# Expert seats two slots apart, another order of ring slots, and down of expert 30 ahead of up of expert 31

**Trace summary.** The page is one execution under the profiler, slowest core; times in us unless marked ns, Lnnn a source line. Parts: engine busy times, 40 slices in busy tenths (PEclk is TensorE's granted clock), DMA queues, the critical chain, the costliest instruction groups (busy, mean ns, idle before and its releaser), DMA issues.

```text
span 1526.2 us, 23043 instructions
## 1 busy us (share of the span) xinstructions
PE 1444.5 (95%) x6797; PEld 1004.7 (66%) x6797; DVE 1213.9 (80%) x1560; ACT 1027.5 (67%) x1337; POOL 290.4 (19%) x110
## 2 busy tenths in 40 slices
PE   6999999999998889999999999999999999999993
PEld 4998999989887655655655665555555555555551
DVE  4665455655654899999999999999989999999982
ACT  4563434334545588887888887788878887878772
POOL 3000000000000003000100103344433434353430
PEclk9999999999998899999999999999999999999997
DMA  9864455645455499999999999999999999999973
GB/s 209 223 160 123 133 138 146 160 137 186 175 184 194 200 403 399 418 420 420 416 418 419 419 415 420 421 419 418 410 420 413 417 411 416 415 414 415 413 303 119
DMA packets 172655, 486.86 MB, mean 319 GB/s; under 512 B 14049, under 2 KB 112417, under 8 KB 122289
## 3 DMA queue, kind: packets, MB, share of 16 engines
q1 hardware_dynamic: 168944, 478.52, 81.8%
q0 software_dynamic: 3376, 6.67, 2.3%
q10 hardware_dynamic: 288, 1.05, 0.2%
HBM read 477.80 MB, written 20.97 MB: 327 GB/s over the span
## 4 chain that ended last, share of the span: by engine, by line
PE 62%; DMA 27%; DVE 5%; issue 3%; ACT 2%; SPq 1%; DVEq 0%; ACTq 0%; POOLq 0%
DMA raw<-in_w_exp_gate_dram 24%; PE bank L1927 9%; PE bank L1948 8%; PE bank L1928 7%; PE bank L1660 6%; PE bank L1662 6%; PE bank L1661 6%; PE bank L1938 3%; DVE lo L436 3%; PE bank L1939 2%; PE bank L1872 2%; PE bank L1870 2%; PE bank L1871 2%; DMA raw<-in_w_exp_down_dram 2%; PE bank L1915 1%
## 5 line engine op out<-in xcount | busy, mean ns | idle before, releaser
L436 DVE TENSOR_TENSOR lo<-raw,hi 128x1024 fp32r<-128x1024 f32 x640 | 739.1, 1217 | 34.9 <-ACT hi L430 31.8
L430 ACT CAST hi<-raw 128x1024 fp32r<-128x1024 f32 x640 | 634.2, 1046 | 160.3 <-DMA raw<-in_w_exp_gate_dram 81.5
L1927 PE MATMUL bank<-hi,xs 128*128 128x512 f32 x1024 | 434.4, 424 | 31.6 <-DVE lo L436 31.6
L1928 PE MATMUL bank<-lo,xs 128*128 128x512 f32 x1024 | 405.5, 396 | 0.0
L394 DVE TENSOR_TENSOR lo<-raw,hi 128x1024 fp32r<-128x1024 f32 x130 | 158.5, 1225 | 186.9 <-ACT hi L386 186.7
L1927 PEld LDWEIGHTS bank<-hi,xs 128*128 128x128 f32 x1024 | 192.8, 188 | 164.2 <-DVE lo L436 124.9
L386 ACT CAST hi<-raw 128x1024 fp32r<-128x1024 f32 x130 | 135.7, 1048 | 180.0 <-PE bank L1662 141.1
L700 POOL DMA_INDIRECT token_sums<-yrow,idx x32 | 155.5, 4861 | 508.4 <-DVE yrow L1534 496.5
L1660 PE MATMUL bank<-uh,hi 128*128 128x272 f32 (+1 forms) x784 | 227.7, 290 | 2.9 <-DVE lo L394 2.9
L1948 PE MATMUL bank<-raw,hf 128*64 128x512 f32 x512 | 226.6, 595 | 0.0
L1661 PE MATMUL bank<-ul,hi 128*128 128x272 f32 (+1 forms) x784 | 224.5, 286 | 0.0
(11 more groups left out here) (314 smaller groups left out, 1192.7 us busy)
## 6 DMA issues: line engine op xcount, KB each, us to landing
raw<-in_w_exp_gate_dram SPq DMA_DIRECT2D x128, 1024.0 KB, 24.5
raw<-in_w_exp_up_dram SPq DMA_DIRECT2D x128, 1024.0 KB, 24.7
raw<-in_w_exp_down_dram SPq DMA_DIRECT2D x128, 1024.0 KB, 23.1
raw<-in_w_in_dram SPq DMA_DIRECT2D x48, 1024.0 KB, 6.2
raw<-in_w_out_dram SPq DMA_DIRECT2D x16, 1024.0 KB, 5.0
resid<-in_x_dram SPq DMA_DIRECT2D x1, 2048.0 KB, 9.1
resid<-in_x_dram POOLq DMA_DIRECT2D x1, 2048.0 KB, 11.2
out_dram<-res SPq DMA_DIRECT2D x4, 512.0 KB, 2.7
```

Source lines behind the costliest of these rows:

```text
L430: act.copy(hi[(u.h0 + s) % SPLIT][:, :], raw[u.slot][:, s * HALF:(s + 1) * HALF]).then_inc(hi_ready, 1)
L436: dve.tensor_tensor(lo[(u.h0 + s) % SPLIT][:, :], raw[u.slot][:, s * HALF:(s + 1) * HALF], hi[(u.h0 + s) % SPLIT][:, :].bitcast(F32), ALU. ...
L1927: pe.matmul(bank[b][:, :], x, part(hi[g], i % 2, 512), start=(q == 0 and i == 0), stop=False)
L1928: ins = pe.matmul(bank[b][:, :], x, part(lo[g], i % 2, 512), start=False, stop=(q == 3 and i == 3))
```

**Starting point.**

| | before |
|---|---|
| median of 3 runs | 1528.24 us (1526.92 to 1528.55) |
| the profiled execution's own time | 1528.2 us |
| its span in the trace | 1526.2 us |
| granted TensorE clock, mean | 0.985 of full speed |
| TensorE matmul busy | 1444.5 us, 95% |
| VectorE busy | 1213.9 us, 80% |
| ScalarE busy | 1027.5 us, 67% |
| DMA | 486.86 MB, mean 319 GB/s |
| chain of waits, by engine | PE 62%, DMA 27%, DVE 5%, issue 3%, ACT 2% |

**Computes.**

```python
def hier_moe(u, w_rg, b_rg, w_re, b_re, w_g, w_u, w_d):     # 4 groups of 8 experts, D_EXPERT 512
    ...                                                     # combine: top-1 group, top-2 experts in it
    for g in range(N_GROUPS):
        hg = jax.nn.silu(jnp.einsum('nd,edf->nef', xt, w_g[g])) * jnp.einsum('nd,edf->nef', xt, w_u[g])
        y = y + jnp.einsum('nef,efd->nd', hg * combine[:, g, :, None].astype(hg.dtype), w_d[g])
```

**Change tried.** It changes three things. The ring's order: units 0 to 8 have nine slots, units 9 and 10 take the slots of units 0 and 1, and the three remaining slots (`LATER`) are first used by units 11, 12 and 13; the `lo` halves of units 0 and 1 are made earlier. The seats: seat number c*32+b of an expert lies in slot 2*b+c, in `xs` and in `pick`. The last step: gate of expert 31, down of expert 30, up of expert 31, down of expert 31, in the loads and on ScalarE, VectorE and TensorE.

```diff
-        RING_ORDER = [(U_EXP + i) % RAW for i in range(RAW)] + list(range(RAW, RING))
+        AT_ONCE = [(U_EXP + i) % RAW for i in range(RAW)] + list(range(RAW, RAW + 3))
+        LATER = list(range(RAW + 3, RING))
+        RING_ORDER = AT_ONCE[2:] + AT_ONCE[:2] + LATER
...
+        END_HALVES = (0, 2, 4, 6, 8, 10, 12, 12, 12, 14, 16, 18)
+        def end_unit(j, n):
+            return expert_unit_at(8 + j - PER, X0 + FIRST_HALVES + END_HALVES[j] - STEP_HALVES, n, STEP_HALVES * n)
...
+        def seats_apart(rows):
+            return rows.rearrange("p k (b c) -> p k b c", c=2)
+        def in_turn(seats):
+            return seats.rearrange("p k (c b) -> p k b c", c=2)
...
@@ SyncE: the last step and the first loads
+                n = E * r + E - 1
+                for j in range(PER):
+                    if j >= 8 + SPLIT_DOWN:
+                        sp.wait_ge(native_used, 2 * (n - 2) + j - 9)
+                    else:
+                        sp.wait_ge(lo_ready, step_unit(j, n - 1).h + 2)
+                    load(end_unit(j, n), columns_of(E - 2, j - 4) if 4 <= j < 8 else
+                         rows_of(wg if j < 4 else wu, E - 1, j % 4))
...
             for j in range(PER):
-                if j == 1:
+                if j in (1, 2):
+                    sp.wait_ge(lo_ready, first_unit(j - 1, 0).h + 2)
+                elif j == 3:
                     sp.wait_ge(xall_mm, KD)
-                elif j == 3:
+                elif j == 5:
                     sp.wait_ge(weights_ready, 1)
-                elif j >= 4:
+                elif j >= 6:
                     sp.wait_ge(lo_ready, first_unit(j - 4, 0).h + 2)
                 load_step(1, j, 1)
@@ ScalarE: the rows of an expert, and behind the loop
-                return act.copy(xs[:, ks, 0:SLOTS], xall[:, ks, bass.ds(at, SLOTS)])
+                return act.copy(seats_apart(xs[:, ks, 0:SLOTS]), in_turn(xall[:, ks, bass.ds(at, SLOTS)]))
...
+                hi_of(act, end_unit(11, n - 1))
+                hi_of(act, last_unit(0, r))
                 act.wait_ge(halves_used, last_unit(0, r).h)
                 up_lo(n - 1)
-                for q in range(SPLIT_DOWN):
-                    hi_of(act, last_unit(q, r))
-                result_lo(n - 2)
+                hi_of(act, last_unit(1, r))
                 hidden_out(n - 1)
                 result_lo(n - 1)
@@ VectorE: ahead of the gather, in it, and behind the loop
+            lo_of(dve, first_unit(0, 0))
             dve.tensor_copy(window[:, :], first[:, :]).then_inc(window_next, 1)
...
-                    ins = dve.tensor_scalar(pick[:, t, :], count[:, 1:SLOTS + 1], key[:, t, bass.ds(e, 1)], None,
-                                            ALU.is_equal)
+                    ins = dve.tensor_scalar(pick[:, t, :].rearrange("p (b c) -> p b c", c=2),
+                                            count[:, 1:SLOTS + 1].rearrange("p (c b) -> p b c", c=2),
+                                            key[:, t, bass.ds(e, 1)], None, ALU.is_equal)
...
-            lo_of(dve, first_unit(0, 0))
             for q in range(4):
                 gathered_out(4 * q + 1)
                 gathered_out(4 * q + 3)
                 first_rows_lo(q, 0)
-                if q == 1:
+                if q == 0:
                     lo_of(dve, first_unit(1, 0))
...
+                result(n - 2)
+                lo_of(dve, end_unit(10, n - 1))
+                lo_of(dve, end_unit(11, n - 1))
+                lo_of(dve, last_unit(0, r))
                 hidden(n - 1)
-                for q in range(SPLIT_DOWN):
-                    lo_of(dve, last_unit(q, r))
-                result(n - 2)
+                lo_of(dve, last_unit(1, r))
                 hidden_lo(n - 1)
                 result(n - 1)
@@ TensorE: behind the loop, which now ends at E - 1
+                for q in range(4):
+                    rows_unit(0, q, end_unit(q, n - 1))
+                    if q == 2:
+                        hidden_t(n - 2)
+                pe.wait_ge(y_ready, 4 * E * r + 4 * (E - 2))
+                down([end_unit(4 + q, n - 1) for q in range(4)], n - 2)
+                for q in range(4):
+                    rows_unit(1, q, end_unit(8 + q, n - 1))
...
                 hidden_t(n - 1)
                 pe.wait_ge(y_ready, 4 * E * r + 4 * (E - 1))
                 down([last_unit(q, r) for q in range(4)], n - 1)
```

More of the change, by code:

```diff
@@ L410, in expert_unit_at, with unit_at_once @@
         def expert_unit_at(u, halves_before, turns, more):
-            s = RING_ORDER[u % RING]
-            front = len(range(s, U_EXP, RAW)) if s < RAW else 0
-            return Unit(s, turns + (front + u // RING), halves_before, more + halves_before)
+            s = RING_ORDER[(u - 2) % RING]
+            before = len(range(s, U_EXP, RAW)) if s < RAW else 0
+            before += (s in AT_ONCE[:2]) - (s in LATER[1:])
+            return Unit(s, turns + (before + u // RING), halves_before, more + halves_before)
+        def unit_at_once(i):
+            s = AT_ONCE[i]
+            return Unit(s, len(range(s, U_EXP, RAW)), X0 + 2 * i, X0 + 2 * i)
         def first_unit(i, r):
+            if i < 2 and isinstance(r, int) and r == 0:
+                return unit_at_once(i)
             return expert_unit_at(i, X0 + 2 * i, ROUND_TURNS * r, ROUND_HALVES * r)
@@ L539, in loop_and_last @@
             def loop_and_last(r):
-                with sp.Fori(2, E) as e:
+                with sp.Fori(2, E - 1) as e:
                     n = E * r + e
@@ L548, in loop_and_last @@
                         load_step(e, j, n)
+                n = E * r + E - 1
[6 more added lines that the diff above has]
+                         rows_of(wg if j < 4 else wu, E - 1, j % 4))
                 for q in range(4):
-                    sp.wait_ge(lo_ready, step_unit(q, E * r + E - 1).h + 2)
+                    sp.wait_ge(lo_ready, end_unit(q, n).h + 2)
                     load(last_unit(q, r), columns_of(E - 1, q))
@@ L583, in _ @@
                     for i in range(8):
-                        if i >= 4 + SPLIT_DOWN:
-                            sp.wait_ge(native_used, 2 * E * r + i - 9)
+                        if SPLIT_DOWN <= i < 4:
+                            sp.wait_ge(native_used, 2 * E * r + i - 5)
                         else:
-                            sp.wait_ge(lo_ready, step_unit(i + 4, E * r - 1).h + 2)
+                            sp.wait_ge(lo_ready, end_unit(i + 4, E * r - 1).h + 2)
                         load_first(i, r)
@@ L1021, in _ @@
                 step(1, False)
-                with act.Fori(2, E) as e:
+                with act.Fori(2, E - 1) as e:
                     step(e, True)
                 n = E * r + E
+                at = at_of(E - 1)
+                act.wait_ge(halves_used, end_unit(0, n - 1).h - 2 * SPLIT_DOWN)
+                expert_rows_hi(at, slice(0, KD)).then_inc(xs_hi, 1)
+                up_lo(n - 2)
+                hi_of(act, end_unit(0, n - 1))
+                hi_of(act, end_unit(1, n - 1))
+                result_lo(n - 3)
+                hi_of(act, end_unit(2, n - 1))
+                hi_of(act, end_unit(3, n - 1))
+                hi_of(act, end_unit(4, n - 1))
+                hidden_out(n - 2)
+                hi_of(act, end_unit(5, n - 1))
+                gate_lo(n - 1)
+                hi_of(act, end_unit(8, n - 1))
+                gate_silu(n - 1)
+                hi_of(act, end_unit(9, n - 1))
+                result_lo(n - 2)
+                hi_of(act, end_unit(10, n - 1))
+                hi_of(act, end_unit(11, n - 1))
+                hi_of(act, last_unit(0, r))
                 act.wait_ge(halves_used, last_unit(0, r).h)
                 up_lo(n - 1)
-                for q in range(SPLIT_DOWN):
-                    hi_of(act, last_unit(q, r))
-                result_lo(n - 2)
+                hi_of(act, last_unit(1, r))
                 hidden_out(n - 1)
@@ L1496, in expert_rows_lo @@
             def expert_rows_lo(at, ks):
-                return dve.tensor_tensor(xs[:, ks, SLOTS:2 * SLOTS], xall[:, ks, bass.ds(at, SLOTS)],
-                                         xs[:, ks, 0:SLOTS].bitcast(F32), ALU.subtract)
+                return dve.tensor_tensor(seats_apart(xs[:, ks, SLOTS:2 * SLOTS]), in_turn(xall[:, ks, bass.ds(at, SLOTS)]),
+                                         seats_apart(xs[:, ks, 0:SLOTS].bitcast(F32)), ALU.subtract)
             def at_of(e):
@@ L1600, in _ @@
                 step(1, False)
-                with dve.Fori(2, E) as e:
+                with dve.Fori(2, E - 1) as e:
                     step(e, True)
                 n = E * r + E
+                at = at_of(E - 1)
+                dve.wait_ge(xs_hi, (E - 1) * r + E - 1)
+                expert_rows_lo(at, slice(0, KD)).then_inc(xs_ready, 1)
+                hidden(n - 2)
+                lo_of(dve, end_unit(0, n - 1))
+                lo_of(dve, end_unit(1, n - 1))
+                dve.wait_ge(h_ready, n - 1)
```

(27 more changed lines are left out.)

**Outcome.** The edit saved 0.51% of the run time.

The changed kernel took 1519.82 us (median of 7 runs, 1517.65 to 1523.33) against 1526.92 us before (median of 7, 1526.52 to 1528.55): a ratio of 0.9949, with a 95% interval from 0.9935 to 0.9963. That is about 7 us or 0.5% faster. (The ratios in this document are those on record with their intervals; they differ slightly from the quotient of the two medians, here 0.9954.) The profiled execution took 1518.09 us at a span of 1516.2 us, 10 us shorter than the span before.

A forecast was written before the change was run, and what follows sets the result against it. Loading 403 MB of expert weights was taken as the bound, with DMA engines busy from about 518 us until the loads end. 1528.2 - 3.5 - 4 - 2.5 = 1518.2 us; predicted 1518 us, range 1510 to 1526 us.

The forecast's parts named there:

- three terms: Expert stage: 3.5 us from the gap at 500 us, 4 us from the scatter backlog, 2.5 us from the last step.
- the gap of 500 to 517 us: Transfers stand still while units 9 and 10 wait for the gather; two megabytes, 5.2 us of transfer, would fall into it.
- I count 3.5 us: Gain kept from 5.2 us of transfers moved into the gap, as transfers would now and then wait for a buffer.
- only two or three loads were queued around 560 us: Loads there land 5.6 to 8.0 us after issue; with two fewer queued, transfers will now and then wait for a buffer.
- the scatter put some engines behind: At 1470.5 to 1480 us, some five of sixteen engines lag; seats two apart use twice as many engines, gaining 4 us.
- the backlog of 10 us: Extra work on some five engines after the last issues, 1470.5 to 1480 us at 140 to 190 GB/s; to be about halved.
- new last step (down of expert 30 ahead of up of expert 31): Before the last down at 1490.1 us: expert 30's result comes earlier, expert 31's hidden vector later; 2.5 us gained.
- The strongest way to the other side: Rows go to engines modulo sixteen: even rows use half as many, backlog doubles, about 1532 us; chance of slower 0.07.

**Why the time fell by 7 us, and what of the prediction held.**

The main cause is the seats. With the seats two slots apart alone the kernel took 1516.4 us against 1528.05 us before (ratio 0.9915), with the new ring order alone 1527.3 us and with the new last step alone 1529.1 us, both no measurable difference. An expert's rows are added to a table in DRAM by a scatter. Its traffic shares the DMA engines with the weights. With all rows left out of the scatter the kernel took 1499.9 us, 28 us less, and every expert's step stayed at TensorE's 29.56 us; with the rows in their old slots the steps went up to 30.9 us from 919 us on. With the same rows in other slots the time moved both ways, to 1516.4 us two slots apart and to 1537.4 us four apart, so it counts where the rows lie. (The copies into `xs` are slower with seats four apart, and without rows this cost 13.6 us, 1513.5 against 1499.9 us. With the rows the DMA engines are busy almost without a break from 575 to 1480 us and the last load lands 10.3 us later than before, so most of the loss there comes from the rows; that is argued, not measured alone.) The reading that fits this is that the rows of a few slots go to the same engine, that an expert of 5 to 32 tokens fills only the low ones of 64 slots, and that a load of a weight unit is spread over the engines and is there only when the slowest has delivered, so that the most loaded engine paces the whole stream.

The load of a single engine, and which slots share one, is not seen in any trace; it is inferred from the times, and a path that several engines share would look the same. The tokens of the experts follow from the reference's routing, and counting the rows of the busiest engine for the rule "engine = (slot // 2) modulo 16" gives 64 rows in all before, 46 with seats two apart and 77 with seats four apart. The measured times are 1528.05, 1516.42 and 1537.44 us. From 46 to 64 rows this is 11.6 us / 18 = 0.65 us a row, and from 46 to 77 rows 21.0 us / 31 = 0.68 us a row: nearly one line through three points. The line ends where TensorE sets the pace: without any rows it would give about 1486 us, and the kernel took 1499.9 us. In the changed kernel the steps from expert 18's rows to expert 25's take 30.3, 30.9, 30.9, 30.3, 30.9, 30.3 and 30.9 us; the experts three ahead of them, 15 to 21, have 9, 25, 32, 13, 32, 15 and 31 tokens. With more than 16 tokens the busiest engine gets a second row (seat 16 lies in slot 32, which by the rule shares slot 0's engine), and just these steps take 0.6 us more. The six steps behind them, up to expert 31's rows, go on so (30.9, 30.9, 30.3, 30.3, 30.3 and 30.3 us for 23, 29, 9, 9, 6 and 8 tokens); the distance of three experts was chosen to fit. That a load runs at the pace of its slowest engine is also what the Trainium skill states in "DMA: Bandwidth & Descriptors" (iDMA fabric), and the 28 us less without rows agree with it. The same page, in The descriptor swizzle, gives runs of four neighbouring partitions, repeated after 32, to one engine in a transfer of 128 partitions. For this scatter of 64 rows that would count 128, 90 and 77 rows for the three kernels. It too would put the longer steps behind more than 16 tokens, but by it four slots apart would have been the fastest, and it was the slowest. So here the measurement decides against groups of four; pairs are the one rule tried that gives the right order, which does not exclude others.

The prediction forecast 1518 us, 10 us less, as the sum of three terms. Its steps, one by one:

- That two more loads would fit into the gap of 500 to 517 us was right, and that this would gain 3.5 us was wrong: the ring order alone gave 0.7 us, with an interval that includes no gain at all. The step that failed is "I count 3.5 us". The prediction saw that only two or three loads were queued around 560 us, but charged only 1.7 of 5.2 us for it. Around 541 us a new gap of about 4 us opened, as the buffers come free at the pace of the conversions, so that about 1 us of the 5 us was left.
- That the scatter put some engines behind, and that seats two apart would ease it, was right. Its size, 4 us, was wrong: the seats alone gave 11.6 us. The term was sized by the backlog of 10 us that could be seen behind the last issues. But the ring has 12 buffers, and a fast engine cannot run further ahead than that, so the visible backlog is capped; a load landed after 24.9 us around 1000 to 1030 us and still after 25.0 us around 1400 to 1430 us. What the rows cost in all was 28 us; 22.8 us of it are the difference between steps of 30.9 us and of 29.56 us over the 17 steps from 919 to 1445 us. This mis-sized term was the largest error.
- That the new last step (down of expert 30 ahead of up of expert 31) would gain 2.5 us was wrong: alone it took 1.0 us more in the median, and its interval includes no difference, and its last down started 1.4 us later, of which 0.7 us was there before the last step began. The result of expert 30 left the path as forecast, but the hidden vector of expert 31 took its place.
- The sum of three wrong terms, 10 us, was near the measured 7.1 us by luck, because the errors cancelled: 7.6 us too little for the seats, 2.8 us too much for the ring, 3.5 us too much for the last step. That the terms add up did not hold either: the three parts measured alone add up to 11.3 us, and the whole gave 7.1 us. The strongest way to the other side, an engine chosen by the slot modulo sixteen, so that even slots use half as many engines, did not come true: seats two apart were the faster ones.

The whole change gained less than its one good part. Two traces show 2.55 us of that, all in the last step, as the rows of expert 31 start at 1434.76 and 1434.56 us. With the seats alone the last down began at 1478.52 us, and its part with split weights took 5.55 us:

```profile
1478.52 0.79 PE bank L1947
...
1484.07 7.02 PE bank L1957 x16
```

In the whole change it began at 1480.16 us and took 6.46 us, up to 1486.62 us. TensorE had stood still there for 2.45 us and, after eight short transpositions, for 1.66 us ahead of it, against one stop of 2.09 us with the seats alone. Its granted clock from 1480 to 1485 us was 0.50, the level of 1.2 GHz, against 0.81 with the seats alone:

```profile
1480.00:1485.00 5.00, 4.84 (x11) 3.80 (x12) 0.00 (x0) 0.00 (x0) 0.00 (x0) 0.50 0.00 0
```

and with the seats alone:

```profile
1480.00:1485.00 5.00, 5.00 (x17) 3.34 (x16) 0.00 (x0) 0.00 (x0) 0.45 (x2) 0.81 0.15 20
```

The two medians lie 3.4 us apart, and the whole change's runs scatter over 5.7 us where those of the seats alone scatter over 1.9 us; what is beyond the 2.55 us was not followed up, and the two kernels were not timed side by side.

**What to carry to other kernels.**

Where a stream of loads paces a kernel, count what the smaller transfers put on the most loaded DMA engine, not on their average: 4.19 MB of rows among 487 MB cost 28 us here, and a change of which seat lies in which slot got 11.6 us back. The sign of such an imbalance is a stretch at a fraction of the bandwidth after the last issues; its size has to be read from the pace of the steps and not from that stretch. And before a gap in the transfers is filled, look whether the buffers will be free for the loads that follow: here about 5 us of transfers moved into a gap, and a new gap of about 4 us opened behind it. Measure each part of a change alone: here one part gave all of the gain, and the whole gave less than that part.

**What the runs showed of the hardware.**

- By the rule of pairs (engine = (slot // 2) modulo 16), one row of 8 KB, added in DRAM, takes an engine 0.6 to 0.7 us; this is an estimate from the times above (0.65 and 0.68 us a row, steps of 30.3 and 30.9 us). A megabyte of weights took about 2.5 us on all 16 engines together (419 GB/s from 600 to 900 us).
- Copies into `xs` whose elements are read out of order: with contiguous seats 1.07 us on ScalarE and 1.22 us on VectorE for 128x1024 float32, with seats two apart 1.34 and 1.27 us, with four apart 2.04 and 1.96 us. The Trainium skill says in "SBUF — State Buffer" (Door 1: The DMA port swizzle) that accesses to one 16-byte line (four fp32) run at full bandwidth and that each one that crosses to a new line pays. Here the copies write in order and read in hops of 32 elements with seats two apart and of 16 with four apart, so each hop leaves its line. Two apart it cost ScalarE 0.27 us and VectorE 0.05 us, four apart 0.97 and 0.74 us, so that they took longer agrees with the page.
- One step does not fit the rule of pairs: before the change the step of 30.49 us (981.22 to 1011.71 us) belongs to the expert with 5 tokens, though its busiest engine has two rows by the rule, as that of every other expert has. Also, the single steps with seats four apart (29.9 to 33.9 us) follow no simple count; only their sum does. Which slots share an engine thus stays an inference.
